# All ten staged chunk pairs through five seven-product spans, with the mix norm in the last span and a reordered opening

## The chip, the cores and the metric

The kernel runs as one program on the 8 NeuronCores of one Trainium2 chip. Every core has five engines with queues of their own: PE (TensorE, matrix products into PSUM), DVE (VectorE), ACT (ScalarE), POOL (GpSimd) and SP (SyncE, which issues most transfers). They wait for each other only through semaphores, and each works its queue in order. The metric is the time of one execution on the device in microseconds, that of the slowest core. All cores compute the first feed-forward block and the keys and values of all 1024 prompt tokens; the rest of the layer each computes for its own 128 prompt tokens and 4 sample tokens.

## The reference

One layer of a decoder. The part that the change touches is its beginning:

```python
def rmsnorm(x, g):
    y = x * rsqrt(mean(x * x, axis=-1, keepdims=True) + EPS)
    return y * g

def swiglu_ffn(x, g, w_gate, w_up, w_down):
    h = rmsnorm(x, g)
    return (silu(h @ w_gate) * (h @ w_up)) @ w_down

x = x + 0.5 * swiglu_ffn(x, ffn1_norm, ffn1_w_gate, ffn1_w_up, ffn1_w_down)   # D_MODEL 1024, D_FF 2816
z = rmsnorm(x, mix_norm) @ w_in          # q latent 384, kv latent 256, rope key 32, conv 1024
c_kv = rmsnorm(z_kv, kv_norm)            # keys and values come from it
k_rope = rope(z_kr, pos)
```

After it come latent attention over prompt and paged cache, a convolution module, cross-attention into 256 memory tokens, a second feed-forward block and a final norm. Everything is fp32.

## The kernel before

**Numbers and layout.** `x_res` holds the residual stream turned: 8 blocks (KC) of 128 model rows by T = 1032 token columns (1024 prompt, 8 sample columns). HW = 516 is half of the columns, QW = 258 a quarter, TT = 344 a third. An fp32 product is made as three matmuls of rounded parts: high x high, high x low, low x high. So every operand needs a *high* (ACT copies it, rounding) and a *low* (value minus high): of weights POOL makes the low, of activations DVE. A weight unit is 128 x 512; its high and low live in a *home*.

**The first feed-forward block** (`SevenFFN`, from line 593) runs over 22 chunks of 128 hidden rows, in 11 pairs (groups g = 0 to 10). Pair 0 is plain: gate and up products for four column quarters, then its own down product. Pairs 1 to 10 make gate and up by a seven-product scheme (Strassen and Winograd) over halves of the model rows and of the columns: per chunk 7 units x 2 column quarters x 4 blocks x 3 matmuls = 168 matmuls of 258 columns (`chunk` in `pe`, lines 865 to 899). Its operands A11 to A22 and the sums S1 to S4 of the normed input are made in the opening and during pair 0; DVE, ACT and POOL evict, scale, sum and split beside the products.

**Down products.** Pairs 2 to 9 (`STAGED = (2, 10)`) are *staged*: DVE writes the gated activations and the sums S1 to S4 into `st` and SP stores them to the DRAM tensor `g_keep` (lines 785 and 789). Four *spans* then each take two pairs and make their down product with seven products again: 7 products (p) x 8 tiles (j) x 2 x 3 = 336 matmuls of 258 columns (`span` in `pe`, lines 971 to 993); DVE adds each finished tile to `x_res` (line 1297), SP loads operands (`g_v`) and weights. A product's tile j may begin when the same bank's tile of the product before has been added: there are eight banks. Pairs 1 and 10 are *whole*: 24 tiles of 344 columns, 144 matmuls each (`down`, lines 905 to 949), pair 1's right after its products, pair 10's after the four spans. Pair 0's is made like these too.

**The order around the change** is that of hand-written queues. In the opening (`opening`, `first_opening`, lines 1688 to 1722 and 2279 to 2296) token tiles land, PE turns them, DVE copies them to `x_res`, ACT makes highs, DVE lows; ACT squares `x_in`, takes the square root of the sums (line 572), DVE the reciprocal (576), PE spreads the factors over the partitions into banks 6 and 7 in three parts (584) and ACT copies them to `f_rs` (590). ACT then makes the copies for S1 and S3 (510) ahead of the SiLUs (1030).

After the last span, pair 10's down tiles are added (1302), and tile by tile ACT makes the mix norm's high (462) and DVE its low (466). ACT squares (450) and DVE adds up the squares (457). POOL casts and splits the key/value weights (1642, 1644). PE makes nine key/value products over token tiles 0 to 8 in order (`kv_product`, 24 matmuls of 288 columns each, lines 1741 to 1743), with the token sums of the squares (`own_sums`, 1748 and 1750) after the third. Each token tile is scaled by DVE (2582 to 2598, whose first step needs the square roots of ACT at 2302 to 2304), turned by PE (1761, 1762), and taken by ACT and DVE (2312, 2571). Then follow products of the own tokens (1779). POOL's split of `w_k_up` (1649, 1651) begins when the ninth product is done.

## Time and profile before

| | us |
|---|---|
| median of 3 runs | 1133.99 (1132.43 to 1135.36) |
| the profiled execution | 1132.96 |
| its span on the slowest core, 6 | 1131.1 |
| spans of the eight cores | 1125.2 to 1131.1 |
| PE busy | 1090.9, 96% of the span |
| DVE, POOL, ACT busy | 589.9, 480.6, 403.2 |

The page's rows are from core 6. A group's busy time is a sum over instructions; PE's matmuls overlap, so the mean duration of one is more than the time it adds. What a matmul adds is read from a window with PE busy throughout, divided by the matmuls in it. `PEclk` is the mean clock granted to TensorE as a share of 2.4 GHz; half of it is 1.2 GHz.

### The profile page before, as it was taken

How to read it: one execution, taken by the hardware profiler on the slowest of the kernel's cores; microseconds unless marked ns; L12 is line 12 of the kernel's file. 1: busy time of each engine (PE TensorE's matmuls, PEld its weight loads, DVE VectorE, ACT ScalarE, POOL GpSimd, SP SyncE). 2: the span in 40 equal slices, each digit the busy share in tenths (PEclk: the TensorE clock that was granted, in tenths of full speed). 3: DMA queues.
4: the chain of work that ended last, by engine and by line, in shares of the span. 5: the costliest groups of instructions: out<-in, count | busy, mean ns of one | idle time of the engine just before them, and what ended most of it. 6: DMA issues, size and time to landing. Idle time of an engine off the chain costs nothing.

```text
span 1131.1 us, 21325 instructions; the slowest of 8 cores (1125.2 to 1131.1 us)
## 1 busy us (share of the span) xinstructions
PE 1090.9 (96%) x8799; PEld 1056.0 (93%) x8799; DVE 589.9 (52%) x1350; ACT 403.2 (36%) x867; POOL 480.6 (42%) x355
## 2 busy tenths in 40 slices
PE   5899999999999999999999999798999999999997
PEld 5899999999999999999899999798868899899997
DVE  5676453543544445355787886972378821322201
ACT  4852423333343333335333342742643232220001
POOL 2167546686677768768697684001010000000000
PEclk8999999999999999999899999899999999999999
DMA  7011112323332431436433411238066256979960
GB/s 229 24 38 57 57 37 77 85 91 107 103 96 84 122 104 57 141 85 218 151 127 128 166 57 62 73 94 242 23 197 197 78 169 204 285 235 283 299 249 20
DMA packets 132899, 145.59 MB, mean 129 GB/s; under 512 B 4312, under 2 KB 113437, under 8 KB 131522
## 3 DMA queue, kind: packets, MB, share of 16 engines
q1 hardware_dynamic: 132209, 139.42, 40.8%
q0 software_dynamic: 448, 4.72, 1.2%
q8 instruction: 70, 1.15, 0.4%
q14 instruction: 26, 0.21, 0.1%
q10 hardware_dynamic: 146, 0.09, 0.0%
HBM read 127.42 MB, written 15.87 MB: 127 GB/s over the span
## 4 chain that ended last, share of the span: by engine, by line
PE 85%; DVE 5%; ACT 2%; DMA 2%; POOL 1%; issue 1%; DVEq 0%; POOLq 0%; ACTq 0%; SPq 0%
PE ps L899 11%; PE ps L894 11%; PE ps L898 11%; PE ps L2226 7%; PE ps L989 5%; PE ps L993 5%; PE ps L992 5%; PE ps L2106 4%; PE ps L2242 4%; PE ps L1873 3%; PE ps L1869 2%; PE ps L1779 2%; DVE h_lo L466 1%; PE ps L938 1%; PE ps L933 1%; PE ps L937 1%
## 5 line engine op out<-in xcount | busy, mean ns | idle before, releaser
L899 PE MATMUL ps<-op_hi_S,home_lo 128*128 128x258 f32 x640 | 181.1, 283 | 0.0
L894 PE MATMUL ps<-op_hi_S,home_hi 128*128 128x258 f32 x640 | 180.6, 282 | 0.0
L898 PE MATMUL ps<-op_lo_S,home_hi 128*128 128x258 f32 x640 | 180.1, 281 | 0.0
L894 PE MATMUL ps<-op_hi_A,home_hi 128*128 128x258 f32 x480 | 135.7, 283 | 0.4 <-DVE ps L1225 0.4
L899 PE MATMUL ps<-op_hi_A,home_lo 128*128 128x258 f32 x480 | 135.7, 283 | 0.0
L898 PE MATMUL ps<-op_lo_A,home_hi 128*128 128x258 f32 x480 | 135.4, 282 | 0.0
L1225 DVE TENSOR_TENSOR ps<-st_copy,ps 128x258 f32<-128x258 f32 x98 | 40.9, 429 | 165.3 <-PE ps L899 143.8
L894 PEld LDWEIGHTS ps<-op_hi_S,home_hi 128*128 128x128 f32 x640 | 120.8, 189 | 0.0
L898 PEld LDWEIGHTS ps<-op_lo_S,home_hi 128*128 128x128 f32 x640 | 120.7, 189 | 0.0
L899 PEld LDWEIGHTS ps<-op_hi_S,home_lo 128*128 128x128 f32 x640 | 120.6, 188 | 0.0
L1330 POOL TENSOR_TENSOR home_lo<-home_v,home_hi 128x512 fp32r<-128x512 f32 x80 | 106.0, 1337 | 33.7 <-ACT home_hi L1004 32.2
L989 PE MATMUL ps<-g_hi,home_hi 128*128 128x258 f32 x384 | 109.8, 286 | 3.1 <-DVE x_res L1297 2.8
L992 PE MATMUL ps<-g_lo,home_hi 128*128 128x258 f32 x384 | 109.4, 285 | 0.0
L993 PE MATMUL ps<-g_hi,home_lo 128*128 128x258 f32 x384 | 109.3, 285 | 0.0
L1330 POOL TENSOR_TENSOR home_lo<-f_raw,home_hi 128x512 fp32r<-128x512 f32 x60 | 77.6, 1307 | 69.6 <-ACT home_hi L1004 69.6
L1297 DVE SCALAR_TENSOR_TENSOR x_res<-ps,x_res 128x258 f32<-128x258 f32 x224 | 85.1, 417 | 22.6 <-PE ps L993 22.5
L894 PEld LDWEIGHTS ps<-op_hi_A,home_hi 128*128 128x128 f32 x480 | 90.4, 188 | 0.6 <-DVE ps L1225 0.6
L898 PEld LDWEIGHTS ps<-op_lo_A,home_hi 128*128 128x128 f32 x480 | 90.6, 189 | 0.0
L899 PEld LDWEIGHTS ps<-op_hi_A,home_lo 128*128 128x128 f32 x480 | 90.5, 189 | 0.0
L1004 ACT ACTIVATE home_hi<-home_v 128x512 fp32r<-128x512 f32 x80 | 50.5, 631 | 95.1 <-POOL home_v L1341 95.0
L2226 PE MATMUL ps<-hg,ring_b 128*128 128x132 f32 x704 | 79.7, 276 | 0.0
L2226 PEld LDWEIGHTS ps<-hg,ring_b 128*128 128x128 f32 x704 | 79.4, 190 | 0.0
(424 smaller groups left out, 2609.6 us busy)
## 6 DMA issues: line engine op xcount, KB each, us to landing
g_v<-g_keep SPq DMA_DIRECT2D x28, 516.0 KB, 3.5
f_raw<-in_ffn_w_gate SPq DMA_DIRECT2D x22, 512.0 KB, 4.2
f_raw<-in_ffn_w_up SPq DMA_DIRECT2D x22, 512.0 KB, 4.8
ring_b<-in_ffn_w_gate SPq DMA_DIRECT2D x11, 1024.0 KB, 6.4
ring_b<-in_ffn_w_up SPq DMA_DIRECT2D x11, 1024.0 KB, 8.3
ring_b<-in_ffn_w_down SPq DMA_DIRECT2D x11, 1024.0 KB, 6.9
g_keep<-st SPq DMA_DIRECT2D x8, 1290.0 KB, 7.3
f_raw<-in_ffn_w_down SPq DMA_DIRECT2D x14, 512.0 KB, 4.1
```

The lines of the kernel that those rows point to most:

```text
L894: mm = pe.matmul(out, w, xhi[:, k, q], start=self.STARTS[unit] and k == 0, stop=False, skip_group_check=True)
L898: pe.matmul(out, w, xlo[:, k, q], start=False, stop=False, skip_group_check=True)
L899: mm = pe.matmul(out, lo, xhi[:, k, q], start=False, stop=self.STOPS[unit] and k == KH - 1, skip_group_check=True)
L989: mm = pe.matmul(out, whi, xhi, start=(p in self.SPAN_STARTS and i == 0), stop=False, skip_group_check=True)
L992: pe.matmul(out, whi, xlo, start=False, stop=False, skip_group_check=True)
L993: mm = pe.matmul(out, wlo, xhi, start=False, stop=(p in self.SPAN_STOPS and i == 1), skip_group_check=True)
L1004: act.activation(home_hi[h][:, :], src[:, :], ACT.Copy).then_inc(self.high[0], 1)
L1297: dve.scalar_tensor_tensor(out=x, in0=ps[:, self.SPAN_BANKS[j], 0:QW], scalar=0.5, in1=x, op0=ALU.mult, op1=ALU.add).then_inc(self.added, 1)
L1330: pool.tensor_tensor(home_lo[h][:, :], src[:, :], home_hi[h][:, :].bitcast(F32), ALU.subtract).then_inc(self.low[0], 1)
L2106: mm = pe.matmul(ps[:, OUT_BANK[n % OUTS_HELD], 0:W], ring1.slot(unit)[:, c0:c0 + P], src[:, k, :], start=(k == 0), stop=(k == KC - 1))
L2226: mm = pe.matmul(ps[:, bank, 0:W], ring2.slot(unit)[:, c0:c0 + P], hg[:, k, :], start=(k == 0), stop=(k == KC - 1))
L2242: mm = pe.matmul(ps[:, mb, 0:W], ring2.slot(unit)[:, c0:c0 + P], gated[:, c, :], start=(c == 0), stop=(c == FF_CHUNKS - 1))
```

## The change

- `STAGED` is now (1, 11) and `SPANS` 5: pairs 1 to 10 are all staged and leave through five spans. The whole form with its direct down product is gone for pairs 1 and 10; pair 0 keeps its own. The first loads of the first span are issued in the last pair's place of the queue, once all stores but the last have landed.
- The chunks use seven homes, one for each unit, and the span the same seven.
- The mix norm (`MixNorm`) works in four stages of four blocks with 516 columns: as the last span's products p = 3, 4, 5, 6 finish a quarter of `x_res` each, ACT makes its highs and squares, DVE its lows between the additions of the next product's tiles. POOL adds up the squares (14 additions), the first three between the cast and the split of the key/value weights, with two buffers for the squares. Second-half columns come first.
- The key/value products go in the order 7, 5, 6, 4, 3, 2, 1, 0, 8. The token sums are made in two parts: the second half's after the first product, the first half's after the fourth. `c_st` has a fifth slot. Buffers from `h_end` on change places (`wkv_*`, `ct_*`, `mem_t`, `mk_t`, `v_all`, `gated`).
- The opening: the square-root table is loaded by ACT's first activation; squares of tiles 0 and 1 stand ahead of the first weight highs and those of tile 7 ahead of the last window's highs; the gate weights are loaded ahead of token tile 2; the factors go to spare columns of banks 0 to 5 in one go; the copies for S1 and S3, and DVE's sums from them, come after the first plain chunk's activations.

```diff
-STAGED = (2, FF_CHUNKS // 2 - 1)
-SPANS = 4
+STAGED = (1, FF_CHUNKS // 2)
+SPANS = (STAGED[1] - STAGED[0]) // 2
...
+        class MixNorm:
+            STAGES = [(0, 1), (1, 1), (1, 0), (0, 0)]
...
+            def highs(self, act, stage):
+                for n, k, c0 in self.blocks(stage):
+                    act.activation(h_hi[:, k, c0:c0 + HW], x_res[:, k, c0:c0 + HW], ACT.Copy,
+                                   scale=gains[:, G_MIX + k:G_MIX + k + 1]).then_inc(self.s_hi, 1)
+            def squares(self, act, stage):
+                for n, k, c0 in self.blocks(stage):
+                    if n % 8:
+                        if self.adds(n) >= 2:
+                            act.wait_ge(self.s_acc, self.adds(n) - 1)
+                        out = sq_mix[self.adds(n) % 2][:, :]
+                    else:
+                        out = acc_mix[:, c0:c0 + HW]
+                    act.activation(out, x_res[:, k, c0:c0 + HW], ACT.Square).then_inc(self.s_sq, 1)
...
+            def add(self, pool, stage):
+                for n, k, c0 in self.blocks(stage):
+                    if n % 8:
+                        pool.wait_ge(self.s_sq, n + 1)
+                        pool.wait_ge(self.s_acc, self.adds(n))
+                        acc = acc_mix[:, c0:c0 + HW]
+                        pool.tensor_tensor(acc, acc, sq_mix[self.adds(n) % 2][:, :], ALU.add).then_inc(self.s_acc, 1)
...
+            FACTORS = [(i, 384, P, i * P) for i in range(6)] + [(i, 260, 64, 6 * P + 64 * i) for i in range(4)] + [(4, 260, NS, SEQ)]
...
+                def first_operands():
+                    sp.wait_ge(self.stored, 16 + 16 * (2 * self.N_STAGED - 1))
+                    sp.wait_ge(*self.product_done(self.LAST, 1, self.GATE1, 1))
+                    operand(0, 0)
...
                     plain_highs(0)
+                    act.wait_ge(xt_done, 2 * (QT + 1) + 2)
+                    self.norm.copies(act, "S1", "A22")
+                    self.norm.copies(act, "S3", "A21")
...
+                    if end:
+                        operand_low(0, 2)
                     if c == 0:
                         evict("S3", st[:, 2, :], st[:, 1, :], st[:, 0, :], ALU.subtract, self.event(g, 0, "gated_first1"))
...
-                self.groups(act, plain, group, staged, span)
-                g = self.LAST
-                for k in range(KC):
-                    for tt in range(NTT):
-                        act.wait_ge(*self.tile_added(g, NTT * k + tt))
-                        self.nxt.high(act, tt, k)
-                for k in range(KC):
-                    for tt in range(NTT):
-                        self.nxt.square(act, k, tt)
+                self.groups(plain, staged, span)
+                for stage in range(4):
+                    act.wait_ge(*self.span_tile(self.added, SPANS - 1, stage + 3, 7))
+                    if stage == 1:
+                        act.wait_ge(*self.span_low(SPANS - 1, 13))
+                    self.nxt.highs(act, stage)
+                    self.nxt.squares(act, stage)
...
+                            if last and p >= 4 and j % 2:
+                                self.nxt.low(dve, p - 4, j // 2)
...
+        KV_ORDER = (7, 5, 6, 4, 3, 2, 1, 0, 8)
+        KV_BANK, KV_LAG = (3, 0, 2, 1, 6), 4
...
-                if n == 2:
+                if n == 1:
                     ffn1.gate_load(sp, 0)
...
             pool.wait_ge(wkv_in, 16)
+            pool.wait_ge(*ffn1.span_low(SPANS - 1, 9))
             pool.tensor_copy(wkv_hi[:, :, :], wkv_raw[:, :, :]).then_inc(wkv_split, 1)
+            mix_n.add(pool, 0)
             pool.wait_ge(wkv_split, 1)
             pool.tensor_tensor(wkv_lo[:, :, :], wkv_raw[:, :, :], wkv_hi[:, :, :].bitcast(F32), ALU.subtract).then_inc(wkv_split, 1)
+            for stage in range(1, 4):
+                mix_n.add(pool, stage)
...
+            for n in range(QT + 1):
+                kv_product(n)
+                if n == 0:
+                    token_sums(1)
+                if n == 3:
+                    token_sums(0)
+                if n >= KV_LAG:
+                    kv_turned(n - KV_LAG)
...
-            act.activation(x_stats[:, 2, 15:16], epsc[:, 0:1], ACT.Copy)
+            act.activation(x_stats[:, 2, 15:16], epsc[:, 0:1], ACT.Sqrt)
...
             def first_opening():
+                ffn1_n.squares(act, 0)
+                ffn1_n.squares(act, 1)
                 ffn1.plain_high(act, 0, 0)
+                ffn1.plain_high(act, 0, 1)
...
-                    for i in X_OF_WINDOW[q]:
+                    for i in ((2, 3), (4, 5), (8, 6, 7), ())[q]:
                         ffn1_n.squares(act, i)
                 ffn1_n.spread_root(act)
```

## Rows read from the trace of the kernel before

**Rows 1.** The page: each engine's busy us (share of span), instructions.

```profile
PE 1090.9 (96%) x8799; PEld 1056.0 (93%) x8799; DVE 589.9 (52%) x1350; ACT 403.2 (36%) x867; POOL 480.6 (42%) x355
```

**Rows 2.** PE's waits: engine line waited for: us in total, times, longest.

```profile
PE ps L853 <- DVE op_lo_A L559: 6.5, 1, 6.5
PE ps L1741 <- DVE x_res L1302: 5.8, 1, 5.8
...
PE ps L989 <- DVE x_res L1297: 2.8, 1, 2.8
...
PE ps L853 <- ACT f_silu L1030: 1.7, 1, 1.7
...
PE ps L584 <- DVE x_stats L576: 1.0, 1, 1.0
...
PE ps L853 <- ACT f_rs L590: 0.5, 1, 0.5
```

**Rows 3.** Windows by stage: us, busy us (x instructions), PEclk, DMA share, GB/s.

```profile
142.36:165.00 22.64, 22.64 (x147) 22.64 (x145) 13.59 (x29) 4.69 (x9) 10.21 (x8) 1.00 0.08 24
527.94:574.53 46.59, 43.49 (x339) 43.04 (x337) 35.36 (x70) 18.48 (x29) 35.31 (x26) 0.93 0.46 148
654.93:695.13 40.20, 40.20 (x339) 40.20 (x337) 30.17 (x64) 12.12 (x18) 25.14 (x18) 1.00 0.12 40
695.13:724.41 29.28, 23.07 (x147) 22.52 (x145) 27.07 (x47) 13.22 (x24) 7.42 (x2) 0.99 0.13 41
724.41:766.02 41.61, 38.12 (x274) 36.72 (x274) 33.99 (x115) 22.14 (x68) 5.04 (x4) 0.93 0.46 135
```

**Rows 4.** Single lines, all instructions: duration ns min/median/max, first and last start us.

```profile
L466 DVE SCALAR_TENSOR_TENSOR h_lo<-x_res,gains,h_hi x24: 558/560/5048, 699.1 to 725.2; 128x344 fp32r<-128x344 f32 x24
...
L533 POOL TENSOR_TENSOR op_lo_S<-op_v_S,op_hi_S x12: 1286/1302/1760, 62.0 to 93.2; 128x516 fp32r<-128x516 f32 x12
L533 DVE TENSOR_TENSOR op_lo_S<-op_v_S,op_hi_S x4: 931/936/1409, 93.6 to 99.2; 128x516 fp32r<-128x516 f32 x4
...
L1297 DVE SCALAR_TENSOR_TENSOR x_res<-ps,x_res x224: 408/413/430, 533.7 to 695.3; 128x258 f32<-128x258 f32 x112
```

**Rows 5.** Timeline of POOL, last span and after: start us, us, what.

```profile
678.94 1.30 POOL L1387 TENSOR_TENSOR home_lo<-span_raw,home_hi 128x512 fp32r<-128x512 f32 x1 [2.98 <-ACT home_hi L1067]
...
701.49 2.11 POOL L1642 CAST wkv_hi<-wkv_raw 128x2304 fp32r<-128x2304 f32 x1 [9.73 <-DMA wkv_raw<-in_w_in]
703.67 5.31 POOL L1644 TENSOR_TENSOR wkv_lo<-wkv_raw,wkv_hi 128x2304 fp32r<-128x2304 f32 x1
```

**Rows 6.** Timeline of ACT, the opening.

```profile
15.34 0.63 ACT L1016 ACTIVATE home_hi<-f_raw 128x512 fp32r<-128x512 f32 x1 [8.22 <-DMA f_raw<-in_ffn_w_gate]
...
41.67 1.04 ACT L567 ACTIVATE x_in<-x_in 128x1024 f32<-128x1024 f32 x1
...
42.87 1.28 ACT L572 ACT_TABLE_LOAD   x1
...
49.49 5.04 ACT L510 ACTIVATE op_v_S<-x_res,gains 128x516 f32<-128x516 f32 x8
54.55 1.28 ACT L1030 ACT_TABLE_LOAD   x1
```

**Rows 7.** Timeline of DVE: the end of pair 9, and the first span.

```profile
488.35 4.41 DVE L1225 TENSOR_TENSOR st<-st 128x516 f32<-128x516 f32 x3
...
537.84 1.91 DVE L1212 TENSOR_TENSOR g_lo<-g_v,g_hi 128x1032 fp32r<-128x1032 f32 x1 [2.71 <-ACT g_hi L1070]
```

**Rows 8.** Timelines of PE, and of DVE, in the key/value stage.

```profile
737.02 1.97 PE L1750 MATMUL ps<-ones,acc_mix 128*128 128x1 f32 x18
...
745.63 0.38 PE L1741 MATMUL ps<-wkv_hi,h_hi 128*128 128x288 f32 x1
...
765.66 0.41 PE L1761 MATMUL ps<-ident,c_st 128*128 128x128 f32 x2 [2.53 <-DVE ct_lo L2571]
...
762.03 2.34 DVE L2592 TENSOR_TENSOR c_st<-kr_a,kr_b 8x32 f32<-8x32 f32 x1
```

774 lines of the change are left out of this document (299 added, 475 removed).

## The prediction

> **What bounds the kernel now.** I read the page first: TensorE is busy 96% of the span [rows 1], so time can only come from fewer columns or from the few places where TensorE stands. Next the waits of TensorE [rows 2]: five in the stretches that the change rewrites. 6.5 us before the first product, 1.0, 0.5 and 1.7 us in the opening, 2.8 us in the first span, 5.8 us before the first key/value product. Last the windows by stage [rows 3]: pair 1's own down product takes 22.64 us with TensorE busy throughout, an undisturbed span 40.20 us, the last pair's down product with the wait behind it 29.28 us, and from there to the second own product (my fixed point, because the remaining 365 us are the same work in both kernels) 41.61 us. The first span takes 46.59 us, 6.4 more than the others, at a mean clock of 0.93.
>
> **Part 1: two down products out, one span in.** Out go 2 x 144 matmuls of 344 columns, in come 336 of 258. The first down product is 22.64 us (0.157 us a matmul), the last one is busy 23.07 us in its window plus the tail [rows 3]; the span is 40.20 us (0.120 us a matmul). The up and gate products of pairs 1 and 10 keep their 14 units per chunk, so they cost the same. DVE loses 48 additions of 344 columns and four `f_glo` operations per chunk in two pairs and gains 56 additions of 258 and the S sums of two pairs; inside the pairs this hides, as in the eight staged pairs that show no TensorE wait. Stores and operand loads of two more pairs (3.6 MB each way on SP's queue) lie beside products of 20 us; the queue's first operand now waits until the last pair's first store has landed. Its cue is S3, which DVE makes right after the pair's first chunk, about when the first operand was issued so far, and no product asks for that operand for most of a chunk, so I cost it at nothing; if that cover is gone, each microsecond is one of entry.
>
> **Part 2: entering the first span (+2.0).** The last pair is now staged, so before DVE may add the first tiles it makes S1, S2 and S4. The same three took 4.41 us a pair earlier, because POOL runs beside them [rows 7]. In the kernel before, DVE stood 2.71 us at this place, waiting for `g_hi` [rows 7]. TensorE waits there for DVE's additions, which free the banks. 4.41 less the 2.71 that are free leaves 1.7, and what the three hold up POOL, on whose sums `g_hi` waits, gives a little more: I take +2.0. Bounds: 0 (all of it in the idle time) and +4.4 (none).
>
> **Part 3: the opening (-4.0).** A square-root table is loaded at the very start instead of 1.28 us before the root, and token tile 7's squares (1.04 us) move ahead of the last highs [rows 6]. Root and reciprocal come 2.3 us earlier, so the 1.0 us wait of the spreading matmuls goes [rows 2]; TensorE's own products are next, so more than 1.0 is not to be had. The factors now go to spare columns of banks that no product waits for: the 0.5 us go. The eight `op_v_S` copies (5.04 us) leave ScalarE's queue ahead of the SiLUs [rows 6], and the 1.7 us go; the SiLUs, with their 1.28 us table load, then end before TensorE has done 48 matmuls of 0.12 us. The copies and DVE's sums come later instead; their users are the S units of pair 1, which starts two chunks before its down product, at 142.36 - 336 x 0.12 = 102 us [rows 3]. The plain second chunk and its down product, which lie between, are the cover; were it gone, TensorE would stop at the first unit of pair 1. The first gate load moves ahead of token tile 2. ScalarE stood 8.22 us until it landed at 15.34 [rows 6]; since the first product needs both, only the later of the two counts. Two squares of 1.04 us now stand ahead of the first highs, in that idle time. I take -0.8; bounds +2.1 (both squares in the way) and -6.5 (the whole wait). Sum 1.0 + 0.5 + 1.7 + 0.8 = 4.0.
>
> **Part 4: the last span and what follows (-27.6 to the fixed point).** Before, the fixed point lay 766.02 - 654.93 = 111.1 us after the last span's start, through the last down product. Now the mix norm's highs (ScalarE), lows (DVE) and the accumulation of the squares (POOL, 14 additions of 516 columns in place of DVE's 21 of 344) begin with the last span's fifth product. DVE's part fits: per two tiles two additions and one low against 1.44 us of TensorE. POOL's does not. Its queue after the span's last weight low at 678.94 + 1.30, that is 25.3 us into the span [rows 5], is: the cast of the key/value weights 2.11, their lows 5.31 [rows 5], 14 additions of 1.30 (the median of POOL's 516-column operation [rows 4]) = 18.2. In addition POOL and DVE shut each other out: DVE's low of 344 columns takes 0.56 us at the median but 5.05 while POOL makes `wkv_lo`, and POOL's 516-column operation goes from 1.29 to 1.76 when a DVE operation with two SBUF inputs comes between [rows 4], 0.46 a time. Sixteen lows meet this queue; with 15 holds 6.9. Gaps of 0.05 each add 0.7. So the last square is added at 25.3 + 2.1 + 5.3 + 18.2 + 6.9 + 0.7 = 58.5 us. Who waits for it: TensorE's second group of token sums, with five products and everything later queued behind it in order, and, through the two square buffers, ScalarE's square root, on which DVE's scaling of every token hangs. **POOL is the new bound here.** From there: ten of the twenty sum matmuls at 1.97/18 us = 1.1, one product 3.2 and one turn 0.3 (two products and a turn took 6.6 between the sums and 745.63 [rows 8]), then as before from the sixth product to the fixed point 766.02 - 745.63 = 20.4 [rows 8], in which 2.5 us are TensorE waiting for DVE, itself held 2.34 us by POOL's `wk_lo` [rows 8]; that stays. 58.5 + 1.1 + 3.2 + 0.3 + 20.4 = 83.5, so 83.5 - 111.1 = -27.6. Bounds: below, nobody holds anybody; then POOL ends by 51.6, and TensorE itself is the bound, 40.2 + 5 x 3.2 + 2.2 + 0.3 = 58.7 to the sixth product instead of 63.1: 4.4 us less. Above: `wkv_lo` stops DVE for 5 us, TensorE has eight banks (5.7 us) in hand and stands some 2 us in the last product; this is inside POOL's 58.5, unless holds are longer than 0.46.
>
> The Trainium skill ("SBUF — State Buffer", section "Who interferes with whom") speaks against moving additions to POOL: a DVE instruction with two SBUF inputs and a GpSimd instruction that reads SBUF exclude each other, and the later one is blocked for the whole of the other. The 5.05 us beside `wkv_lo` agree [rows 4]; by the rule taken at its word, with holds of the 0.56 us that a low lasts, the sum would end 1.5 us later (15 x 0.10).
>
> **Sum**: -22.64 (pair 1's down product) + 40.20 (span) - 27.6 (last span to the fixed point, the last down product being in it) + 2.0 - 4.0 = -12.0 us. The profiled execution took 1132.96 us, 1131.1 of it span, 1.9 around it; the median of the three runs is 1133.99. 1133.99 - 12.0 = **1122.0 us**.
>
> **Rivals.**
> - *No lock cost, TensorE bound* (25%). If the holds fall into TensorE's 5.7 us of banks and POOL finishes near 52: 1122.0 - 4.4 = 1117.6. For: the two queues interleave, half of the lows may find POOL waiting. Against: POOL has no idle time from 25 us on.
> - *The clock* (18%). After 2.8 us of idle TensorE was granted half its clock in the first span, mean 0.93 over 46.59 us, 3.3 us lost [rows 3]; likewise 0.93 over 41.61 us in the key/value stage. My sum carries the first loss on and counts on full clock (2.9 us) after the last span. If the waits in the last product and at the sums bring the clock down, and entry costs its full 4.4: 1122.0 + 3.3 + 2.4 = 1127.7.
> - *The new opening does not do what it says* (8%): tile 2 or the two squares come in the way of the first product, or the late copies stop pair 1: 1122.0 + 4.0 = 1126.0.
> - *Slower than before* (5%): POOL's additions also shut out DVE's additions of tiles from PSUM, two for each POOL operation at 0.38 us, both ways: 14 x 0.76 = 10.6, and `wkv_lo` stops the span's tiles for its whole 5.3: 1122.0 + 15.9 = 1137.9. It decides from 12.0/14 = 0.86 us extra per POOL addition. Against it: 224 such additions between 408 and 430 ns [rows 4], with POOL at work beside most.
>
> **How the numbers follow.** Forecast 44%, rivals 25, 18, 8 and 5. A measurement here tells about 0.3% (3.4 us) from no change. The first four lie more than 3.4 us below 1134 and hold 95%; 3% of that I give to several bad ends coming together, which would leave no measurable change: faster 0.92, same 0.03, slower 0.05. The range takes rival one with 2.6 us of better opening (1115) to the clock rival with 1.3 us more (1129); what lies outside is the slower rival and the ends of the unknown costs, together some 15 to 20%.
>
> **What would show it.** In the changed profile: no 344-column matmuls after the opening's; the opening's three short waits gone; a first span of 46 to 51 us after a TensorE wait on `x_res`; POOL without a gap from 25 us into the last span to about 58, with additions of 1.3 to 1.8 us; DVE lows of over 1 us, one of some 5 beside `wkv_lo`; the sixth key/value product about 63 us after that span's start. Wrong would be: a TensorE wait at pair 1's S units, DVE's tile additions over 0.45 us, or POOL idle while TensorE waits at the sums.

## The result and the profile after

| | before | after |
|---|---|---|
| median of 4 runs each, us | 1133.61 (1132.43 to 1135.36) | 1122.62 (1122.01 to 1122.77, median 1122.46, without one run, see below) |
| ratio | | 0.99, 95% interval 0.9881 to 0.9919 |
| profiled execution, its span, us | 1132.96, 1131.1 | 1122.01, 1120.2 (core 1) |

In some executions, of any of these kernels, the cores of one die or of both run at a lower granted clock for a part of the time; such totals, and such cores in the stretches where it shows, are left out of every number that follows, so that means are over fewer than eight cores where I say so.

Forecast were 1122.0 us and a change of -12.0; measured are 1122.62 and -11.0, a gain of one per cent whose interval lies clear of no change. TensorE's busy time in the page of the changed kernel (busy us, share of the span, instructions) fell by 7.8 us, its share rose by one point [rows 1]:

```profile
PE 1083.1 (97%) x8847; PEld 1048.0 (94%) x8847; DVE 600.5 (54%) x1329; ACT 402.6 (36%) x849; POOL 525.4 (47%) x383
```

I read the same marks of TensorE's timeline on all eight cores and take means, because the profiled core is 6 before and 1 after. "S unit" is the start of pair 1's first matmul on an S operand.

| stretch, mean of 8 cores, us | before | after | change | forecast |
|---|---|---|---|---|
| start to first product | 17.4 | 17.2 | -0.2 | -0.8 |
| first product to first S unit | 90.7 | 85.9 | -4.8 | -3.2 |
| first S unit to first span | 419.5 | 397.75 | -21.8 | -22.6 |
| first span | 44.4 | 46.3 | +1.9 | +2.0 |
| the span more | | 40.24 | +40.2 | +40.2 |
| last span's start to the fixed point | 110.5 | 84.2 | -26.3 | -27.6 |
| mean span of a core | 1128.2 | 1117.5 | -10.7 | -12.0 |

The fixed point (second own product) to the end takes 365 us in both. TensorE's waits on core 1 (engine, line, what it waited for: us in total, times, longest), against [rows 2]:

```profile
PE ps L931 <- issue: 3.4, 1, 3.4
PE ps L812 <- DVE op_lo_A L558: 2.0, 1, 2.0
PE ps L931 <- DVE x_res L1173: 2.0, 1, 2.0
PE ps L852 <- ACT st_copy L1029: 1.7, 1, 1.7
...
PE ps L1617 <- POOL acc_mix L464: 0.6, 1, 0.6
PE ps L1603 <- issue: 0.4, 1, 0.4
```

The three short waits of the opening are gone. Ahead of the first product TensorE waits 2.0 us for the low instead of 6.5, but now also up to 4.4 us for a token tile. 3.4 us in the first span took the place of 2.8 (3.4 to 4.1 on the eight cores, 2.2 to 2.8 before). The view names no releaser for it (`issue`); what stands on VectorE at that time is these three sums, and TensorE starts again at 512.54, right behind the first of the additions:

```profile
506.97 5.13 DVE L1123 TENSOR_TENSOR st<-st 128x516 f32<-128x516 f32 x3
512.02 1.41 DVE L1173 SCALAR_TENSOR_TENSOR x_res<-ps,x_res 128x258 f32<-128x258 f32 x4
```

New are 2.0 us in the last span and, on four cores, 0.4 to 1.75 us for `st_copy` in the last pair. The windows (us, busy us and instructions of PE, PEld, DVE, ACT, POOL, PEclk, DMA share, GB/s) of the first span, the one before the last, the last, and from the first key/value product to the fixed point, against [rows 3]:

```profile
503.21:548.62 45.41, 41.96 (x339) 41.78 (x337) 39.41 (x68) 17.07 (x24) 37.58 (x27) 0.96 0.54 179
629.10:669.34 40.24, 40.24 (x339) 40.24 (x338) 32.46 (x64) 15.11 (x21) 31.73 (x23) 1.00 0.45 145
669.34:712.63 43.29, 40.93 (x339) 40.36 (x337) 39.39 (x68) 20.05 (x32) 37.41 (x22) 1.00 0.19 61
712.63:753.80 41.17, 36.34 (x274) 34.43 (x274) 37.08 (x106) 20.72 (x59) 17.83 (x13) 0.99 0.41 120
```

In the first span TensorE is granted 0.96 of its full clock (0.93 to 0.96 on all eight cores; before, three of them had 1.00), behind its wait. After the last span it runs at 0.99 to 1.00, where the kernel before had 0.93 to 0.95.

Single lines (duration in ns min/median/max, first and last start), against [rows 4], and POOL in the last span and after it, against [rows 5]:

```profile
L456 DVE SCALAR_TENSOR_TENSOR h_lo<-x_res,gains,h_hi x16: 745/1125/4954, 694.3 to 723.1; 128x516 fp32r<-128x516 f32 x16
...
L464 POOL TENSOR_TENSOR acc_mix<-acc_mix,sq_mix x14: 1280/1570/1734, 697.2 to 726.2; 128x516 f32<-128x516 f32 x14
...
L1173 DVE SCALAR_TENSOR_TENSOR x_res<-ps,x_res x280: 408/412/430, 512.0 to 717.7; 128x258 f32<-128x258 f32 x140
```

```profile
694.64 2.57 POOL L1500 CAST wkv_hi<-wkv_raw 128x2304 fp32r<-128x2304 f32 x1
697.19 5.17 POOL L464 TENSOR_TENSOR acc_mix<-acc_mix,sq_mix 128x516 f32<-128x516 f32 x3
702.31 5.59 POOL L1503 TENSOR_TENSOR wkv_lo<-wkv_raw,wkv_hi 128x2304 fp32r<-128x2304 f32 x1
707.86 6.87 POOL L464 TENSOR_TENSOR acc_mix<-acc_mix,sq_mix 128x516 f32<-128x516 f32 x4
715.57 4.71 POOL L464 TENSOR_TENSOR acc_mix<-acc_mix,sq_mix 128x516 f32<-128x516 f32 x3 [0.84 <-ACT sq_mix L451]
721.28 6.51 POOL L464 TENSOR_TENSOR acc_mix<-acc_mix,sq_mix 128x516 f32<-128x516 f32 x4 [1.01 <-ACT sq_mix L451]
```

From 694.64, that is 25.3 us into the span, POOL has cast (2.57), three additions, `wkv_lo` (5.59), then four, three and four additions of 1.57 us at the median. The last one ends at 727.79, 58.5 us into the span, which is the forecast to the tenth. But POOL stood twice, 0.84 and 1.01 us, for ScalarE's squares, and I had said that it would not. That small miss is what the last experiments are about.

### The profile page after: what moved, and what is told of

Read it like the earlier page. It is cut to its first block, busy times and chain, and to the rows that moved or that the text cites. A ratio compares the mean times of both kernels' runs of the same rounds, so it can differ in the third digit from the quotient of the medians.

```text
span 1120.2 us, 21458 instructions; the slowest of 8 cores (1114.5 to 1120.2 us)
## 1 busy us (share of the span) xinstructions
PE 1083.1 (97%) x8847; PEld 1048.0 (94%) x8847; DVE 600.5 (54%) x1329; ACT 402.6 (36%) x849; POOL 525.4 (47%) x383
## 3 DMA queue, kind: packets, MB, share of 16 engines
q8 instruction: 70, 1.15, 0.4%
## 4 chain that ended last, share of the span: by engine, by line
PE 90%; DVE 3%; DMA 2%; issue 2%; POOL 1%; ACT 1%; SPq 0%; DVEq 0%; POOLq 0%; ACTq 0%
PE ps L857 12%; PE ps L852 12%; PE ps L856 12%; PE ps L2094 7%; PE ps L931 5%; PE ps L935 5%; PE ps L934 5%; PE ps L1974 4%; PE ps L2110 4%; PE ps L1741 3%; PE ps L1737 2%; PE ps L1647 2%; PE ps L812 1%; PE ps L816 1%; PE ps L815 1%
## 5 line engine op out<-in xcount | busy, mean ns | idle before, releaser
L931 PE MATMUL ps<-g_hi,home_hi 128*128 128x258 f32 x560 | 159.1, 284 | 5.4 <-issue 3.4
L934 PE MATMUL ps<-g_lo,home_hi 128*128 128x258 f32 x560 | 158.7, 283 | 0.0
L935 PE MATMUL ps<-g_hi,home_lo 128*128 128x258 f32 x560 | 158.6, 283 | 0.0
L1123 DVE TENSOR_TENSOR ps<-st_copy,ps 128x258 f32<-128x258 f32 x120 | 50.7, 429 | 188.7 <-PE ps L857 181.8
L1173 DVE SCALAR_TENSOR_TENSOR x_res<-ps,x_res 128x258 f32<-128x258 f32 x280 | 104.2, 416 | 18.7 <-PE ps L935 18.5
L931 PEld LDWEIGHTS ps<-g_hi,home_hi 128*128 128x128 f32 x560 | 106.5, 190 | 6.0 <-issue 3.6
L934 PEld LDWEIGHTS ps<-g_lo,home_hi 128*128 128x128 f32 x560 | 106.4, 190 | 0.0
L935 PEld LDWEIGHTS ps<-g_hi,home_lo 128*128 128x128 f32 x560 | 106.3, 190 | 0.0
```

The costliest lines, as they stand in the source:

```text
L931: mm = pe.matmul(out, whi, xhi, start=(p in self.SPAN_STARTS and i == 0), stop=False, skip_group_check=True)
L934: pe.matmul(out, whi, xlo, start=False, stop=False, skip_group_check=True)
L935: mm = pe.matmul(out, wlo, xhi, start=False, stop=(p in self.SPAN_STOPS and i == 1), skip_group_check=True)
L1123: dve.tensor_tensor(out, a, b, op).then_inc(self.evicted, 1)
L1173: dve.scalar_tensor_tensor(out=x, in0=ps[:, self.SPAN_BANKS[j], 0:QW], scalar=0.5, in1=x, op0=ALU.mult, op1=ALU.add).then_inc(self.added, 1)
```

## The experiments

All are edits of the changed kernel, and all but the totals are read from the same marks as in the table above.

### What the entry of the first span waits for

**e1_sums_late**

```diff
-                        evict("S1", st[:, 0, :], st[:, 0, :], st[:, 2, :], ALU.add, self.event(g, 1, "gated_first1"))
-                        evict("S2", st[:, 1, :], st[:, 1, :], st[:, 0, :], ALU.subtract, self.event(g, 1, "S1"))
-                        evict("S4", st[:, 4, :], st[:, 3, :], st[:, 1, :], ALU.add, self.event(g, 1, "S2"))
...
+                LATE_AT = [(1, 7), (3, 7), (5, 7)]
...
+                            if q == 0 and (p, j) in LATE_AT:
+                                late_sum(self.LAST, LATE_AT.index((p, j)))
```

> Edit on the changed kernel: of the last pair, S1, S2 and S4 are made by VectorE after the additions of tiles (1,7), (3,7) and (5,7) of the first span instead of ahead of its first addition, and their store is issued behind the next span's loads. My reading of the entry (part 2): in the changed kernel TensorE stands 3.4 to 4.1 us in the first span for a bank, while VectorE makes these three (5.13 us on core 1), and half clock follows. If so, that wait goes, the first span takes about 40.3 us like the others instead of 45.4 to 47.1, and the time falls by 5 to 6 us, to 1117. Rival one: the three only come to lie elsewhere and VectorE, with lows of 2.2 us in every product of this span, falls behind later: a wait of about 2 us appears in products 3 to 6, time 1119 to 1120. Rival two: the wait is not theirs but that of the low of g_v ahead of them (2.26 us): a wait of 2 us and more stays at the same place.

Measured: first span 45.5 us (mean of 8; 46.3 in the changed kernel), mean core span 1117.0 instead of 1117.5, time 1121.1 and 1121.6 us where I expected 1117. TensorE still waits 2.9 to 3.3 us, now for tiles 4 to 7 of the first product. VectorE on core 4 (start us, us, what, idle before it):

```profile
503.71 2.22 DVE L1117 TENSOR_TENSOR g_lo<-g_v,g_hi 128x1032 fp32r<-128x1032 f32 x1
505.85 1.41 DVE L1182 SCALAR_TENSOR_TENSOR x_res<-ps,x_res 128x258 f32<-128x258 f32 x4
511.23 1.89 DVE L1117 TENSOR_TENSOR g_lo<-g_v,g_hi 128x1032 fp32r<-128x1032 f32 x1 [3.97 <-ACT g_hi L1015]
```

It stands 3.97 us before the low of operand 3, for a high that ScalarE has queued behind the highs of T3, which wait for POOL's sums (T1 to T4 are the sums of weights that the seven products need). So taking the three sums away gives back 0.8 us, and a second cause lay behind them. Both rivals miss: the wait did not scatter over later products and did not stay at the first bank.

**e5_entry_both** has e1's late sums and, in addition:

```diff
-                        for m in range(2, 6):
-                            span_high(0, m)
+                        span_high(0, 2)
+                        span_high(0, 3)
+                        operand_high(0, 3)
+                        span_high(0, 4)
+                        span_high(0, 5)
```

> Edit on the changed kernel: late S1, S2 and S4 as in e1_sums_late, and ScalarE makes the high of the first span's fourth operand (g_hi of product 3) ahead of the highs of T3 instead of behind them. e1 took the three sums away and TensorE's wait only moved: 2.9 to 3.3 us, now for the additions of tiles 4 to 7 of product 0, which stand in VectorE's queue behind the low of that operand; VectorE was idle 3.97 us for its high, and ScalarE stood behind the sums of T3 on POOL. Theory now: two things end this wait one behind the other, the sums (part 2's) and the high behind POOL. Both gone, the first span takes 40.3 to 41 us on every core and no half clock follows; span of each core 5 to 6 us shorter than in the changed kernel, time about 1117 where nothing disturbs. Rival: POOL is the bound itself, its lows of T3 and T4 come when product 2 and 3 ask for them, and TensorE waits 1 to 3 us there: first span 42 to 44.

Measured: first span 45.7 us (6 cores), a wait of 3.2 to 3.6 us, now from 14.5 us into the span (from 6 in the changed kernel, from 9 in e1). The theory fell in its number of causes. VectorE on core 0:

```profile
505.92 2.75 DVE L1186 SCALAR_TENSOR_TENSOR x_res<-ps,x_res 128x258 f32<-128x258 f32 x8
513.81 1.90 DVE L1121 TENSOR_TENSOR g_lo<-g_v,g_hi 128x1032 fp32r<-128x1032 f32 x1 [5.14 <-ACT g_hi L1015]
```

The same picture one operand further: it stands 5.14 us for the high of operand 4, behind the highs of T4. POOL itself was in time for the products here, so the rival is not shown either.

**e2_operand_late** and **e6_store_late** ask what the `st_copy` wait in the last pair is, where TensorE waits for a bank until ScalarE has copied a product out of it (first diff e2, second e6).

```diff
-                    if end:
-                        operand_high(0, 0)
                     def part(s):
...
                     silu_first(1)
+                    if end:
+                        operand_high(0, 0)
```

```diff
-                    sp.wait_ge(self.stored, 16 + 16 * (2 * self.N_STAGED - 1))
+                    sp.wait_ge(self.stored, 16 + 16 * (2 * self.N_STAGED - 2))
...
                     weights(0, 1, 1)
+                    first_store(g)
```

> Edit on the changed kernel: in the last pair's second chunk ScalarE makes the high of the first span's first operand after the SiLUs of that chunk, and VectorE its low together with that of the second operand, instead of ahead of the evictions that TensorE waits for. In the changed kernel TensorE stands 0.4 to 1.7 us on cores 1, 2, 4 and 7 in this chunk, on none of the others; the queue's first operand now waits for the last pair's first store. If ScalarE, blocked on that transfer, is the cause (my part 1 priced this cue at nothing), the wait goes on these four cores, every core's last pair ends 396.8 us after the first S unit, and the slowest core gains what it lost: 1 to 1.7 us, time 1121 to 1122. Rival: the low of the operand (1.2 us, later now) comes in the way of the first span instead, and its wait of 3.4 to 4.1 us grows by as much: time unchanged or 1 us more.

> Edit on the changed kernel: the first store of the last pair is issued behind the first operand and the first weights of the first span instead of ahead of them, so that the operand no longer waits for it to land. In e2_operand_late the waits of 0.4 to 1.7 us in the last chunk went from there and came back as 0.3 to 2.4 us at the first product of the span: what is late is the operand's transfer, not ScalarE's place for it. Theory: the operand was issued 3 us after S3 was ready (484.00 to 487.06 on core 1), waiting for the store; 3 us earlier, the waits of ScalarE's copy (0 to 1.7 us in the changed kernel, mean 0.7 over the cores) are gone or under 0.3 on every core, and the last pair ends 396.8 us after the first S unit. Rival: the transfer itself is slow beside the other cores' loads (6 us for 512 KB), or its issue waits for the product of the first unit anyway; then waits of up to 1.7 us stay on some cores.

Measured: first S unit to first span 398.3 us in e2 and 398.0 in e6 (8 cores each), 397.75 in the changed kernel, 396.8 without any wait; e2 took 1121.7 to 1122.7 us. In both the `st_copy` wait is gone and TensorE waits at the first product of the span instead, 0.3 to 2.4 us in e2, 1.3 to 3.0 on four cores of e6. The wait went where I expected it to go, but no time was gained, so neither expectation held; the rivals were right in that. VectorE on core 0 of e6 shows why:

```profile
489.94 1.80 DVE L1117 TENSOR_TENSOR g_lo<-g_v,g_hi 128x1032 fp32r<-128x1032 f32 x1 [1.94 <-ACT g_hi L1015]
...
500.49 1.23 DVE L1117 TENSOR_TENSOR g_lo<-g_v,g_hi 128x1032 fp32r<-128x1032 f32 x1 [5.08 <-ACT g_hi L1015]
```

The low of operand 1 stands 5.08 us ahead of the evictions that free the span's first banks: it waits for ScalarE's high, and this for the operand's transfer, which landed at 499.4.

**e9_entry_all** takes everything that waits for a transfer or for POOL out of the way of what frees a bank.

```diff
+                        operand_high(0, 1)
+                        span_high(0, 2)
+                        span_high(0, 3)
+                        for p in range(2, 5):
+                            operand_high(0, p)
+                        span_high(0, 4)
...
-                LATE_AT = [(1, 7), (3, 7), (5, 7)]
+                LATE_AT, LOWS_AT = [(1, 7), (3, 7), (5, 7)], [(0, 2), (1, 0), (1, 4), (2, 4), (3, 4)]
```

> Edit on the changed kernel, entry of the first span alone: late S1, S2 and S4 (as e1), the last pair's first store behind the first operand and weights (as e6), and in the queues nothing that waits for a transfer or for POOL ahead of what frees a bank: ScalarE makes the highs of operands 1 to 4 behind the last SiLUs and ahead of the highs of T3 and T4, VectorE the lows of operands 1 to 3 one product nearer to their use. e1 and e5 took one cause away each and TensorE's wait of about 3.3 us only moved, from the span's ninth to its twelfth and then to its seventeenth microsecond; each time VectorE stood before an operand's low whose high ScalarE had queued behind sums of weights on POOL, and the additions behind it. Theory: it is this order, not the amount of work, so with all of it gone the last pair ends 396.8 to 397.3 us after the first S unit and the first span takes 40.3 to 41 us on every core at full clock, where the changed kernel has 397.7 and 46.3 on the mean. Rival: POOL's chain of T1 to T4 and their lows, or the 4.9 MB that all cores load in these 25 us, is the bound itself; then 2 us and more of waiting stay, at a weight's low or an operand's transfer.

Measured: 1117.5 us (1117.37 to 1117.55), against 1122.0 to 1122.8 of the changed kernel, and against 1122.85 to 1124.81 of e10 below, which keeps the changed kernel's entry and ran on the same chip as e9. Mean core span 1113.0 instead of 1117.5. First S unit to first span 396.8 us on the mean of 8 cores, no `st_copy` wait. First span 41.9 us, 40.2 on two cores, up to 43.6 on others. The windows of the first and of a later span on core 0, and a wait of core 1:

```profile
500.04:540.27 40.23, 40.23 (x338) 40.23 (x337) 39.22 (x67) 16.75 (x24) 38.26 (x26) 1.00 0.58 178
580.51:620.75 40.24, 40.24 (x338) 40.24 (x337) 32.47 (x64) 15.11 (x21) 31.75 (x23) 1.00 0.46 145
```

```profile
PE ps L939 <- POOL home_lo L1263: 1.9, 4, 0.6
```

Order was most of it. The rival has its share on six cores: one to four short waits for weight lows of POOL, 0.4 to 1.9 us in total. The granted clock is 1.00 in this span on all eight cores.

### What sets the end of the last span

**e3_lo_quarters**

```diff
-            pool.tensor_tensor(wkv_lo[:, :, :], wkv_raw[:, :, :], wkv_hi[:, :, :].bitcast(F32), ALU.subtract).then_inc(wkv_split, 1)
+            for n in range(4):
+                k = slice(2 * n, 2 * n + 2)
+                pool.tensor_tensor(wkv_lo[:, k, :], wkv_raw[:, k, :], wkv_hi[:, k, :].bitcast(F32), ALU.subtract).then_inc(wkv_split, 1)
```

> Edit on the changed kernel: the split wkv_lo on POOL is made in four pieces of 128x576 instead of one of 128x2304. In the changed kernel one VectorE low lasts 4.95 us beside it and TensorE stands 1.99 us in the last product. My reading: POOL's queue sets the end of this stage (its last addition of squares 58.5 us after the last span's start), so the 1.99 us go, TensorE then waits 2 to 3.5 us at the second group of token sums instead of 0.6, and the fixed point (second own product) stays within 1 us of 84.15 us after the last span's start; time 1122 to 1123.5. Rival one: VectorE's block is the real loss (TensorE bound): the fixed point comes 2 us earlier, time 1120.5. Rival two: VectorE still waits for all of the split, because pieces in a row leave it no turn: low of about 5 us and the 1.99 us stay.

Measured: fixed point at 85.2 us (6 cores; 84.2 in the changed kernel), time 1123.7 us. TensorE's 2.0 us in the last product are gone, the first key/value product starts 40.4 us into the span instead of 43.3, and TensorE waits at the first group of token sums and, on two cores, for a low instead (core 1):

```profile
PE ps L1614 <- POOL acc_mix L464: 2.5, 1, 2.5
...
PE ps L1605 <- DVE h_lo L456: 1.0, 1, 1.0
```

The four pieces took 7.42 us instead of 5.59; three lows of VectorE of 1.26 us each now run beside them, where one of 4.95 us stood beside the whole. With the 2.0 us of TensorE gone the fixed point still did not come earlier, so VectorE's block of 5 us is hidden, as expected; my place for the new wait (second group) was wrong.

**e7_adds_narrow**

```diff
-                        acc = acc_mix[:, c0:c0 + HW]
-                        pool.tensor_tensor(acc, acc, sq_mix[self.adds(n) % 2][:, :], ALU.add)
+                        acc = acc_mix[:, c0:c0 + 16]
+                        pool.tensor_tensor(acc, acc, sq_mix[self.adds(n) % 2][:, 0:16], ALU.add)
```

> This leaves out part of the computation: of the 14 additions of squares on POOL each takes 16 of its 516 columns, so the mix norm's sums are incomplete; every wait and semaphore stays, wkv_lo is in four pieces as in e3_lo_quarters. That one measured 85.2 us from the last span's start to the second own product, the changed kernel 84.15. My reading: POOL's additions (1.66 us each with VectorE's holds, 23.3 us together) are the bound behind wkv_lo. Without them TensorE is the bound: 40.2 for the span, 16 for five products, 2.5 for the sums and turns, 20.4 to the fixed point: 79 to 80 us, VectorE's lows at 0.95 us instead of 1.1. Rival: VectorE, or its lows and scalings, is the bound by itself; then the fixed point stays at 83 us or more.

Measured: fixed point at 77.9 us (4 cores), 6.3 less than the changed kernel, 7.3 less than e3, and 1.1 less than the lower end that I expected. The lows and the narrow additions (core 6):

```profile
L456 DVE SCALAR_TENSOR_TENSOR h_lo<-x_res,gains,h_hi x16: 740/754/1926, 691.9 to 713.1; 128x516 fp32r<-128x516 f32 x16
...
L464 POOL TENSOR_TENSOR acc_mix<-acc_mix,sq_mix x14: 220/391/1037, 694.8 to 715.8; 128x16 f32<-128x16 f32 x14
```

Lows fall from 1.13 us at the median to 0.75 when no full addition stands beside them. TensorE's only long wait up to the fixed point is the one of 2.5 us right before it. VectorE's last addition of a tile starts 43.0 us into the span instead of 48.3.

**e10_tail**

```diff
+                                act.activation(wkv_hi[:, :, :], wkv_raw[:, :, :], ACT.Copy).then_inc(wkv_split, 1)
...
-            pool.tensor_copy(wkv_hi[:, :, :], wkv_raw[:, :, :]).then_inc(wkv_split, 1)
-            mix_n.add(pool, 0)
...
+        sq_mix += [at("sq_mix%d" % (2 + n), [P, HW], S1_AREA + 2080 * n) for n in range(3)]
```

> Edit on the changed kernel, last span alone: ScalarE makes wkv_hi (ahead of its last weight high) instead of POOL, wkv_lo is in two pieces and comes ahead of all additions, and the squares of the first half get three more buffers. With POOL's additions cut to a fraction the fixed point came at 77.9 us instead of 84.15 (85.2 with wkv_lo in four pieces), so POOL's chain is the bound. It loses the cast (2.57 us), and its waits for squares (1.85 us), and gains a hold of about 0.5: last addition at about 55 us instead of 58.5. Then TensorE is next, with a wait of 0 to 2 us beside wkv_lo: fixed point at 80 to 81.5 us after the last span's start. Rival: ScalarE's highs come later by the cast (2 us) and VectorE behind them; the additions of tiles fall behind the banks, and the fixed point stays at 83 to 84.

Measured: fixed point at 84.2 us (8 cores), no gain; 1122.85 to 1124.8 us. POOL on core 4, whose last span starts at 666.81:

```profile
693.04 1.29 POOL L1250 TENSOR_TENSOR home_lo<-span_raw,home_hi 128x512 fp32r<-128x512 f32 x1 [5.14 <-ACT home_hi L1012]
694.30 6.21 POOL L1509 TENSOR_TENSOR wkv_lo<-wkv_raw,wkv_hi 128x1152 fp32r<-128x1152 f32 x2
700.47 5.16 POOL L468 TENSOR_TENSOR acc_mix<-acc_mix,sq_mix 128x516 f32<-128x516 f32 x3
...
713.29 4.71 POOL L468 TENSOR_TENSOR acc_mix<-acc_mix,sq_mix 128x516 f32<-128x516 f32 x3 [0.84 <-ACT sq_mix L455]
719.02 6.50 POOL L468 TENSOR_TENSOR acc_mix<-acc_mix,sq_mix 128x516 f32<-128x516 f32 x4 [1.01 <-ACT sq_mix L455]
```

This edit did not shorten POOL's queue, as I had meant it to. ScalarE's cast stands ahead of the last weight high, so POOL's last weight low ends 27.5 us into the span instead of 25.3, and `wkv_lo` in two pieces takes 0.62 us more. With `wkv_lo` and three additions done POOL is 38.8 us into the span, against 38.6 in the changed kernel. So e10 does not tell what a shorter queue would give. What it shows is that three more buffers for the squares leave both waits as they were: the last four additions start at 52.2 us, as there (51.9). They wait for ScalarE's squares, and these follow four highs, which follow VectorE's last tile, still at 48.6 us. The rival is right in that the fixed point stayed, with 1.3 to 2.2 us of TensorE waits for tiles.

**e11_both** is e9 and e10 together.

> Both edits (e9_entry_all and e10_tail) together: a version that should be faster than the changed kernel. If both theories hold, 6 to 7 us from the entry and 2.6 to 4 from the last span, which do not touch: spans of 1105 to 1110 us on undisturbed cores instead of 1114.5 to 1120.2. If only the last span's holds, 1112 to 1117; if only the entry's, 1108 to 1113.

Measured: 1118.03 us (1116.88 to 1118.41), core spans 1108.4 to 1116.6, first span 41.9, fixed point at 84.15: the entry's gain alone, none from the tail, as e9 and e10 had by themselves.

**e12_last_mix** (with e9's entry, `wkv_lo` in two pieces and e10's buffers) attacks that second chain, the highs and squares behind VectorE's last tile.

```diff
-                    self.nxt.highs(act, stage)
-                    self.nxt.squares(act, stage)
+                    if stage < 3:
+                        self.nxt.highs(act, stage)
+                        self.nxt.squares(act, stage)
+                    else:
+                        for j in range(KH):
+                            self.nxt.squares(act, stage, (j,))
+                            self.nxt.highs(act, stage, (j,))
```

> e9_entry_all, and in the last span: wkv_lo in two pieces at its old place, three more buffers for the squares of the first half, and in the last of the four stages ScalarE makes square and high block by block instead of four highs and then four squares. e10_tail took 2.6 us of cast and all waits for buffers off POOL and its last addition still ended 58.7 us after the last span's start: it starts the last four additions at 52.2, after the squares, which follow four highs, which follow VectorE's last addition of a tile at 49.0. Theory now: the bound in the last span is not POOL's queue by itself but VectorE's, whose lows POOL holds up (1.1 us beside full additions, 0.75 beside narrow ones in e7), then the highs, squares and four additions behind its last tile. With the squares 2.6 us earlier the last addition ends at 56 to 57.5 us instead of 58.5, TensorE loses the waits of 2.0 and 0.6 us, and the fixed point comes at 81.5 to 83 us after the last span's start (84.15 in the changed kernel, 84.2 in e10); entry as in e9 (first span 40.2 to 43.6), time 1115 to 1117. Rival: POOL's throughput is the bound after all, or the later highs hold VectorE's last lows up; then the fixed point stays at 84 or more and the time at 1117.5.

Measured: 1117.29 to 1120.6 us (kernel before beside it 1132.5 to 1135.1; ratio 0.9867, 0.9847 to 0.9887); fixed point at 85.1 us (8 cores). POOL on core 1, last span from 663.56:

```profile
702.71 6.68 POOL L468 TENSOR_TENSOR acc_mix<-acc_mix,sq_mix 128x516 f32<-128x516 f32 x4
710.42 11.53 POOL L468 TENSOR_TENSOR acc_mix<-acc_mix,sq_mix 128x516 f32<-128x516 f32 x7 [1.03 <-ACT sq_mix L455]
```

Now the last seven additions run without a gap, and the last one ends at 721.95, 58.4 us into the span once more; I had expected 56 to 57.5. The 1.01 us of waiting ahead of the last four is gone, but `wkv_lo` in two pieces takes 0.62 us more, and the last seven additions take 11.53 us in a row where they took 4.71 + 6.51 = 11.22. TensorE also waits twice 1.03 us for the later lows and then no more at the second group of sums, so here it is not POOL that sets the fixed point.

The reading that fits e10 and e12 is one of two chains that end within 2 us of each other: POOL's own queue, and VectorE's tiles, ScalarE's highs and squares and the four additions behind them, which in the changed kernel is the later one by the 1.01 us that POOL waits for it. No run shortened POOL's queue alone, and e12 relieved the other chain while it lengthened the queue, so that an edit of one leaves the other is argued from these rows, not shown. Only smaller additions (e7) shortened both.

### The opening

**e4_gate_back**

```diff
-                if n == 1:
+                if n == 2:
                     ffn1.gate_load(sp, 0)
```

> Edit on the changed kernel: the first gate load goes back behind token tile 2. I took -0.8 us for this move (bounds +2.1 and -6.5); the changed kernel's first product came at 15.5 to 19.4 us, on the mean 17.2, against 17.4 before, with a wait of 2.9 to 4.4 us for token tile 2 ahead of it. If the load's place costs as much as it gives, first product and time stay within 0.5 us (1122.6). If the move was worth what I took, the first product comes 0.8 us later and the time is 1123.4. Rival: tile 2 arriving later is the real loss of the new opening, then the first product comes 1 to 2 us earlier with the load back, time 1121.

Measured: first product at 16.1 us (4 cores) instead of 17.2, first S unit at 102.9 instead of 103.1; time 1122.7 to 1124.9 us. With the opening unchanged, the mean first product of the other runs lies between 16.8 (e3, 6 cores) and 18.0 us (e9), so the 1.1 us are not clear of that spread. Behind the first product nothing moved.

**e8_opening_undone**

```diff
-            act.activation(x_stats[:, 2, 15:16], epsc[:, 0:1], ACT.Sqrt)
+            act.activation(x_stats[:, 2, 15:16], epsc[:, 0:1], ACT.Copy)
...
-                    for i in ((2, 3), (4, 5), (8, 6, 7), ())[q]:
+                    for i in ((2, 3), (4, 5), (8, 6), (7,))[q]:
...
+                act.wait_ge(xt_done, 2 * (QT + 1) + 2)
+                ffn1_n.copies(act, "S1", "A22")
+                ffn1_n.copies(act, "S3", "A21")
```

> Edit on the changed kernel: three parts of the new opening undone: the first activation is a copy again, so that the square-root table is loaded ahead of the root; tile 7's squares stand behind the last highs; the eight copies for S1 and S3 stand ahead of the SiLUs. I priced them at 1.0 us (root) and 1.7 us (copies). If so, TensorE's waits come back: 1.0 to 1.2 us ahead of the spreading products, 1.5 to 2 us for the SiLUs, and the first S unit starts 2.7 to 3.2 us later behind the first product: 88.6 to 89.1 us instead of 85.9. Rival one: the spreading products have 1.35 us in hand now and the factors have banks of their own, so the root costs nothing and only the 1.7 come back. Rival two: the copies are hidden now, ScalarE having more time ahead of the SiLUs (it stood 4.8 us before the factors); then only the root's part.

Measured: first product to first S unit 90.1 us (2 cores) instead of 85.9. The waits of core 6:

```profile
PE ps L812 <- ACT f_silu L968: 3.1, 1, 3.1
```

There is no wait at the spreading products (rival one), and ScalarE begins to copy the factors on core 6 at 45.38 us, against 45.25 in the changed kernel, so the root's part delays nothing behind it either. The copies alone are worth 3.1 us, not 1.7. The remaining 1.1 us of the difference no long wait accounts for; on core 7, whose granted clock was 0.91 of full from 45 to 60 us, the clock is part of it.

## Why the prediction held, step by step

**Part 1, the products: right.** The span more took 40.24 us, forecast 40.20. "I cost it at nothing" of the transfers was wrong on five of the eight cores: the cover was gone there, 1.0 us on the mean of 8 (397.75 against 396.8), up to 2.1 on one. I named the cue, that the first operand waits for the last pair's first store. e6 took that wait away and gained nothing; e9, which also moved what stands behind a late transfer in the queues, had none of it left.

**Part 2, the entry: right in size (+1.9 for +2.0), half right in mechanism.** The three sums do stand in front of VectorE's additions (5.13 us for three). But taken away they give back 0.8 us (e1), since the 2.71 us of idle time that I counted as free cover [rows 7] is itself such a wait, for `g_hi` behind POOL. What I called cover was the second cause, and e9 shows that all of the 6.0 us over a later span were for the taking but for 1.6. The size is not made of what I had put into it either: the wait grew by 1.4 us (2.5 before and 3.9 after, mean of 8), and the rest is the clock, which was 1.00 in this span on three cores before and on none after, and which my sum left as it was. That the two add up to the forecast is luck.

**Part 3, the opening: -5.0 for -4.0.** The first product came 0.2 us earlier, not 0.8; the gate load's move was worth nothing that e4 could show. The three waits of 3.2 us went as forecast. Their shares were mis-sized: with the copies back in front of the SiLUs the wait is 3.1 us (e8), with the root's part undone it is none. The other 1.6 us I had not seen. TensorE's clock in the start is the likely cause, which no run tested. These are the windows of core 6 from 17 to 25 us, before and after:

```profile
17.00:25.00 8.00, 7.26 (x37) 7.13 (x38) 7.90 (x12) 7.04 (x16) 4.52 (x4) 0.57 0.84 269
```

```profile
17.00:25.00 8.00, 8.00 (x53) 8.00 (x54) 6.22 (x14) 6.83 (x15) 2.54 (x2) 1.00 0.77 236
```

0.57 of the full clock before and 1.00 after, with 37 and 53 matmuls. Over the eight cores it was 0.54 to 0.78 before; after, it was 1.00 on six and 0.8 on two (core 0: 0.61 and 0.81). Which part of the new opening brought this was not tried.

**Part 4, the last span: -26.3 for -27.6.** On the profiled core the sixth key/value product starts 63.2 us after the last span's start, forecast 63.1, and the fixed point follows 21.3 us later, forecast 20.4: TensorE waits 1.5 us for `ct_lo` at its first turns, where the stretch that I took over from before had 1.0, and core 1 runs its last turn at a lower clock. The last addition ends at 58.5 us as forecast, but from other terms: the additions with holds took 23.3 us (14 x 1.66), forecast 18.2 + 6.9 = 25.1; cast and split 0.7 more than in [rows 5]; waits for squares 1.85, forecast 0.7 of gaps. These errors (-1.8, +0.7, +1.15) cancel, so the agreement to the tenth is luck. Against the mean of -26.3, half of the miss is core 6 of before, whose 111.1 us were 0.6 over the mean.

**"POOL is the new bound here" is the step that was too simple.** From 25.3 to 58.5 us POOL is busy but for 1.85 us, so its queue is long enough to be the bound or close to it. But its last four additions wait for squares that hang on VectorE's last tile, as the experiments above found, and by these rows a shorter POOL queue alone would have ended no earlier. Both chains run through the additions: with narrow ones (e7) VectorE's last tile comes 5.3 us earlier and the fixed point 6.3 (7.3 against e3, which has the same pieces), where my bound from below allowed 4.4. How much of this is the additions' own time, and how much is VectorE's 16 lows and POOL's additions holding each other up, no run separates. The Trainium skill ("SBUF — State Buffer", section "Who interferes with whom") has the two as users of one exclusively locked port pair, the loser blocked for the whole of the other's instruction. The rows agree: low 4.95 us beside `wkv_lo`, 1.13 beside additions, 0.75 beside narrow ones. It counts a VectorE instruction with two SBUF inputs, and additions with one input in PSUM stayed at 412 ns (min 408, max 430), which is what sank the slower rival.

**The rivals.** The clock rival did not come where it would have counted: after the last span 0.99 were granted. On core 0 the clock did fall to half behind the wait of 2.0 us in the last product (mean 0.96 over the span), and the first key/value product came 0.7 us later there, but the fixed point lay at 84.15 us as elsewhere, since TensorE still had 0.4 us to wait there for POOL's last addition. The bound by TensorE alone (1117.6) needed POOL to finish near 52; e7 reached that time only without full additions. The slower rival needed 0.86 us extra per addition on the tiles' side and got none.

**Of the signs I had named**, "a first span of 46 to 51 us" holds on four of eight cores (45.4 to 47.1), "POOL without a gap" does not, "one low of some 5 us" does (4.95), and "the sixth key/value product about 63 us" does (63.2).

## What to carry to other kernels

When an engine idles at a place where others wait for it, do not book that idle time as cover before asking what it waits for: it may be the next cause in line, and one cause removed alone then shows little (0.8 of 6.0 us in e1). In hand-ordered queues, put what waits for a transfer or for the slowest engine behind whatever frees a bank; here that order was worth 5 us without a single instruction less. Before moving work to POOL, price it as a pair with VectorE's instructions that read two SBUF tensors, not as a queue of its own. And before an experiment is read as one chain made shorter, add up that chain's own rows: e10 was meant to shorten POOL's queue and did not.

## What the runs showed of the hardware that I had not expected

- Waits of one length had different consequences for TensorE's clock: in e1 a wait of 3.3 us was followed by a mean clock of 1.00 in the span on core 3 and 0.93 on core 4. In the changed kernel the wait of 2.0 us in the last product was followed by half clock on core 0 and by full clock on the other seven. With waits under 1 us only (first span of e9) it stayed at 1.00 on all eight.
- A POOL instruction cut in pieces got longer in sum beside VectorE: `wkv_lo` 5.59 us in one, 6.21 in two (e12), 7.42 in four (e3).
- POOL's cast of 128x2304 took 2.57 us here and 2.11 in [rows 5]; ScalarE made the same in 2.13 (e10). VectorE's copy `x_own`, SBUF to SBUF, took 1.79 us beside POOL's additions and 0.70 in e7.

```profile
core 0: 1114.5 us, clock 0.993
core 1: 1120.2 us, clock 0.996
```

These two lines, spans and granted clocks of two cores in one execution of the changed kernel (us, clock), show how far cores differ that do the same work: 5.7 us. 2.4 of it are there when pair 1 begins, 2.0 more come up to the first span, where core 1 has the `st_copy` wait, and 1.3 behind the fixed point.
